# Weights in transfers of four chunks, in a ring of sixteen and then twenty slots

## The edit

Chunks 0 to 15 still come in pairs, chunks 16 to 655 in transfers of four (2 MB, 16 KB per partition), chunks 656 to 669 in pairs and the last two singly. Up to the FFN the ring has four groups of four slots. From chunk 400 on it has a fifth group, placed over gate1 and merged, whose first load waits for m_lo and x1_done. A transfer waits until the last chunk that its slots held is used.

```diff
+MORE = 4
...
+def transfers():
+    s, n = [], 0
+    while n < NCH:
+        slot = n % RAW if n < FFN0 else (n - FFN0) % (RAW + MORE)
+        size = 4 if QUADS_FROM <= n < NCH - RAW else 2 if n < NCH - 2 else 1
+        s.append((n, size, slot))
+        n += size
+    return s
+FFN0 = FIRST["up", 0]
+QUADS_FROM = RAW
+TRANSFERS = transfers()
+SLOT, USED_BY, ARRIVAL, LANDING = [], [], [], {}
+for _n, _size, _slot in TRANSFERS:
+    _pair = _slot // 2 if _n < NCH - 1 else (RAW + MORE) // 2
+    LANDING[_pair] = LANDING.get(_pair, 0) + 16
+    for _i in range(_size):
+        USED_BY.append(max((m for m, other in enumerate(SLOT) if other == _slot + _i), default=None))
+        ARRIVAL.append((_pair, LANDING[_pair]))
+    SLOT += range(_slot, _slot + _size)
...
-    raw2 = [place(f"raw2_{i}", [P, 2, CW]) for i in range(RAW // 2)]
-    raw = [raw2[i // 2][:, i % 2, :] for i in range(RAW)]
+    raw4 = [place(f"raw4_{i}", [P, 4, CW]) for i in range(RAW // 4)]
...
+    GATE1 = at["top"]
...
+    assert GATE1 + D * 4 == KV0
+    raw4.append(place(f"raw4_{RAW // 4}", [P, MORE, CW], off=GATE1))
+    raw = [raw4[i // 4][:, i % 4, :] for i in range(RAW + MORE)]
+    wlo += [place(f"wlo{RAW + i}", [P, CW], F32R, off=GATE1 + i * CW * 4) for i in range(MORE)]
...
-    raw_in = [sem(f"raw_in{i}") for i in range(RAW // 2)]
-    last_in = sem("last_in")
+    raw_in = [sem(f"raw_in{i}") for i in range((RAW + MORE) // 2 + 1)]
...
-                if n == NCH - 1:
-                    pe.wait_ge(last_in, 16)
-                else:
-                    pe.wait_ge(raw_in[n % RAW // 2], 16 * (n // RAW + 1))
+                arrived, count = ARRIVAL[n]
+                pe.wait_ge(raw_in[arrived], count)
...
-                    t = pe.matmul((S[2] if (u, q // 2) == (23, 3) else MOD[u]).ap[group, cols], cZ[:, k, :], part(raw[n % RAW], i, width), start=k < 4, stop=k >= KD - 4,
+                    t = pe.matmul((S[2] if (u, q // 2) == (23, 3) else MOD[u]).ap[group, cols], cZ[:, k, :], part(raw[SLOT[n]], i, width), start=k < 4, stop=k >= KD - 4,
-            hi, lo = whi[m % HI], wlo[n % RAW]
+            hi, lo = whi[m % HI], wlo[SLOT[n]]
...
-        for m in range(NCH // 2):
-            slot = m % (RAW // 2)
-            if 2 * m >= RAW:
-                sp.wait_ge(w_used, 2 * m - RAW + 2)
-            pair = a["weights"][:, 2 * m * CW:(2 * m + 2) * CW].rearrange("p (i n) -> p i n", i=2)
-            if m < NCH // 2 - 1:
-                sp.dma_start(raw2[slot], pair).then_inc(raw_in[slot], 16)
-            else:
-                sp.dma_start(raw2[slot][:, 0, :], pair[:, 0, :]).then_inc(raw_in[slot], 16)
-                sp.dma_start(raw2[slot][:, 1, :], pair[:, 1, :]).then_inc(last_in, 16)
+        for n, size, slot in TRANSFERS:
+            if USED_BY[n] is not None:
+                sp.wait_ge(w_used, USED_BY[n + size - 1] + 1)
+            elif slot == RAW:
+                sp.wait_ge(m_lo, 4)
+                sp.wait_ge(x1_done, 4)
+            arrived, _ = ARRIVAL[n]
+            chunks = a["weights"][:, n * CW:(n + size) * CW].rearrange("p (i n) -> p i n", i=size)
+            sp.dma_start(raw4[slot // 4][:, slot % 4:slot % 4 + size, :], chunks).then_inc(raw_in[arrived], 16)
...
-                act.wait_ge(raw_in[n % RAW // 2], 16 * (n // RAW + 1))
+                arrived, count = ARRIVAL[n]
+                act.wait_ge(raw_in[arrived], count)
-                act.copy(whi[m % HI], raw[n % RAW]).then_inc(w_hi, 1)
+                act.copy(whi[m % HI], raw[SLOT[n]]).then_inc(w_hi, 1)
...
-            dve.wait_ge(raw_in[n % RAW // 2], 16 * (n // RAW + 1))
+            arrived, count = ARRIVAL[n]
+            dve.wait_ge(raw_in[arrived], count)
-                chunk, x = raw[n % RAW][:, i * width:(i + 1) * width], xs_h[:, k:k + 1]
+                chunk, x = raw[SLOT[n]][:, i * width:(i + 1) * width], xs_h[:, k:k + 1]
...
-                dve.tensor_tensor(wlo[n % RAW], raw[n % RAW], whi[m % HI], ALU.subtract).then_inc(w_lo, 1)
+                dve.tensor_tensor(wlo[SLOT[n]], raw[SLOT[n]], whi[m % HI], ALU.subtract).then_inc(w_lo, 1)
```

## The computation

```python
mod = (silu(c) @ w_ada + b_ada).reshape(nb, 6, 1, 2048)
h = rms_norm(x, g[0]) * (1 + mod[:, 1]) + mod[:, 0]
q, k, v, p, gb, gc, hc, gl = split(h @ w_in)          # w_in 2048 x 10496
br_a = (group_map(pool(p)) * pool_scale) @ w_pool_br
br_b = (gb * causal_dwconv(gc * hc, conv_w)) @ w_conv_br
br_c = dilated_attention(q, k, v, rel_bias) @ w_attn_br
merged = sum(sigmoid(gl)[:, :, i] * branch[i] for i in range(3))
x = x + mod[:, 2] * rms_norm(merged @ w_o, g[1])
up = causal_dwconv((rms_norm(x, g[2]) * (1 + mod[:, 4]) + mod[:, 3]) @ w_up)   # 2048 x 11264
f = (gelu(up[..., :5632]) * up[..., 5632:]) @ w_down
x = x + mod[:, 5] * rms_norm(f, g[3])
```

## Where the time went without the edit

| | |
|---|---|
| median of 3 runs | 1089.48 us (1089.15 to 1093.73) |
| profiled execution, its own time | 1088.21 us |
| its span, core 3 | 1086.4 us (all cores 1083.3 to 1086.4) |
| PE busy | 969.7 us, 89% |
| DVE busy | 745.4 us, 69% |
| ACT busy | 614.9 us, 57% |
| read from HBM | 359.12 MB |

### One profiled run, no edit

One profiled execution on the slowest core, in us unless ns is written; L12 is line 12 of the kernel. 1 busy time (PEld: TensorE's weight loads), 2 busy tenths in 40 slices (PEclk: granted clock), 3 DMA queues, 4 the chain that ended last, 5 costly groups with the idle time before them and its releaser, 6 DMA issues.

```text
span 1086.4 us, 12682 instructions; the slowest of 8 cores (1083.3 to 1086.4 us)
## 1 busy us (share of the span) xinstructions
PE 969.7 (89%) x4680; PEld 613.3 (56%) x4680; DVE 745.4 (69%) x953; ACT 614.9 (57%) x828; POOL 96.2 (9%) x111
## 2 busy tenths in 40 slices
PE   4777879998889797989997898999999999999998
PEld 0135556554466464656654565666666666666664
DVE  1334443332477386848778877999999999987876
ACT  1321222113467374646664667888877888866763
POOL 2000010000200161020003200000001000000000
PEclk9968889999999998989999997999999999999999
DMA  9999999999999999999999999999999999999996
GB/s 276 336 338 340 337 338 340 336 336 339 326 339 340 320 327 342 339 326 331 344 338 332 340 340 338 333 342 340 333 336 340 341 331 342 337 335 337 343 333 238
DMA packets 51568, 361.22 MB, mean 332 GB/s; under 512 B 6779, under 2 KB 7013, under 8 KB 8031
## 3 DMA queue, kind: packets, MB, share of 16 engines
q1 hardware_dynamic: 49072, 352.88, 95.9%
q0 software_dynamic: 2432, 7.52, 2.2%
q10 hardware_dynamic: 2, 0.01, 0.0%
HBM read 359.12 MB, written 1.26 MB: 332 GB/s over the span
## 4 chain that ended last, share of the span: by engine, by line
DMA 42%; PE 38%; DVE 14%; ACT 3%; issue 2%; POOL 1%; SPq 0%; DVEq 0%; ACTq 0%
DMA raw<-in_weights 42%; DVE wlo L1707 10%; PE Y L468 8%; PE Y L470 8%; PE Y L469 8%; PE S L714 2%; ACT whi L1307 2%; DVE t L1590 2%; PE M L714 2%; PE S L468 1%; PE S L469 1%; PE S L470 1%; PE Y L730 1%; PE Y L732 1%; PE Y L731 1%
## 5 line engine op out<-in xcount | busy, mean ns | idle before, releaser
L1707 DVE TENSOR_TENSOR wlo<-raw,whi 128x1024 fp32r<-128x1024 f32 x480 | 585.1, 1261 | 165.5 <-ACT whi L1307 155.1
L1307 ACT CAST whi<-raw 128x1024 fp32r<-128x1024 f32 x480 | 488.4, 1051 | 300.7 <-DMA raw<-in_weights 273.6
L468 PE MATMUL Y<-whi,hMh 128*97 128x512 f32 x672 | 275.7, 410 | 25.5 <-DVE wlo L1707 25.0
L470 PE MATMUL Y<-wlo,hMh 128*97 128x512 f32 x672 | 266.8, 397 | 0.0
L469 PE MATMUL Y<-whi,hMl 128*97 128x512 f32 x672 | 266.6, 397 | 0.0
L468 PEld LDWEIGHTS Y<-whi,hMh 128*97 128x97 f32 x672 | 110.5, 164 | 95.6 <-DVE wlo L1707 52.9
L470 PEld LDWEIGHTS Y<-wlo,hMh 128*97 128x97 f32 x672 | 110.4, 164 | 47.2
L469 PEld LDWEIGHTS Y<-whi,hMl 128*97 128x97 f32 x672 | 110.7, 165 | 41.8 <-issue 1.3
L714 PE MATMUL M<-raw,cZ 128*32 128x512 f32 (+1 forms) x480 | 67.2, 593 | 22.2 <-DMA raw<-in_weights 22.2
L714 PE MATMUL S<-raw,cZ 128*32 128x512 f32 (+1 forms) x352 | 50.2, 618 | 12.2 <-DMA raw<-in_weights 12.2
L468 PE MATMUL Y<-whi,hWh 128*128 128x512 f32 x64 | 30.7, 480 | 26.0 <-DVE wlo L1707 26.0
(11 more groups left out here) (361 smaller groups left out, 998.9 us busy)
## 6 DMA issues: line engine op xcount, KB each, us to landing
raw<-in_weights SPq DMA_DIRECT2D x335, 1024.0 KB, 17.8
xW<-in_xW POOLq DMA_DIRECT2D x4, 1024.0 KB, 25.5
raw<-in_weights SPq DMA_DIRECT2D x2, 512.0 KB, 17.2
x<-in_xN POOLq DMA_DIRECT2D x1, 512.0 KB, 9.1
k_s<-in_k_cache POOLq DMA_DIRECT2D x1, 390.0 KB, 13.4
v_s<-in_v_cache POOLq DMA_DIRECT2D x1, 384.0 KB, 15.2
out_y<-mg SPq DMA_DIRECT2D x3, 128.0 KB, 2.3
vn<-in_w_pool_grp POOLq DMA_DIRECT2D x2, 128.0 KB, 7.7
```

What stands on the lines that cost most here:

```text
L468: pe.matmul(dst, xh, hi, start=first, stop=False, skip_group_check=True)
L470: return pe.matmul(dst, xh, lo, start=False, stop=last, skip_group_check=True)
L1307: act.copy(whi[m % HI], raw[n % RAW]).then_inc(w_hi, 1)
L1707: dve.tensor_tensor(wlo[n % RAW], raw[n % RAW], whi[m % HI], ALU.subtract).then_inc(w_lo, 1)
```

## A guess before measuring

The prediction took the weight stream through the DMA engines to bound the kernel. From 1089.5 us it took 3 us for faster bytes and added 0.5 us for dry engines, giving 1087 us, range 1078 to 1095.

## Measured

The edit saved 1.1% of the run time.

The changed kernel took 1076.59 us (median of 4 runs, 1075.65 to 1078.57), beside 1091.61 us for the kernel before (median of 4 runs, 1089.15 to 1105.82). The ratio is 0.9888, 95% interval 0.9867 to 0.9910: faster by 1.1%, about 12 us. The run of 1105.82 us was in a slower state that some executions of any kernel fall into, and the ratios leave such runs out. In two later comparisons, on two chips of the same kind, the same kernel came to 0.9915 (0.9890 to 0.9941) and 0.9950 (0.9925 to 0.9975).

A forecast was written before the change was run, and what follows sets the result against it.

The forecast's parts named there:

- The limit: Whole kernel: the weight stream bounds it, DMA engines busy nine tenths or more; only byte rate and dry engines count.
- The gain in rate: Weight queue: transfers fall from 337 to about 177, dropping half the small packets; 3 us of gain counted.
- an upper bound of 7.6 us: Weight queue: 160 fewer small packets per engine, at 47 ns each at the most, give up to 7.6 us.
- The evidence against it: Last 10 us, some 4 KB rows: 334 GB/s at share 0.97, no slower per busy time, so bytes limit, not packets.
- Running dry: Weight ring: groups of four freed one pair later shrink least margins from 4.7 and 8.2 us to about zero and 3; 0.5 us lost.
- The way to a slower time: Value and key stages: each late group leaves engines dry 1 to 2 us, six or seven times, giving 1099 us.
- The fifth group: FFN: the fifth group of slots only adds margin that the FFN does not need; no gain counted.
- The sum: Whole kernel: 1089.5 - 3 + 0.5 = 1087 us.

## Looking back

### Why the prediction missed the size of the gain

The prediction gave 1087 us, 0.2% faster, and held a change within 0.5% for the likeliest outcome (0.50, against 0.33 for faster by more than that). The kernel came out 1.1% faster. The main cause of the 1.1% is the cost of a packet on its DMA engine: half as many packets of 16 KB instead of 8 KB carry the same bytes in less time. At their quickest, two packets of 8 KB took 2 x 309 ns, one of 16 KB took 611 ns; in the mean 771.6 and 762.7. The weight queue was busy 1030.4 us instead of 1041.8 on an engine whose share is 0.99, and the spans of the cores fell with it, by 14.0 us in the mean. Side by side on one chip, where the change gained 8.4 us (ratio 0.9915), the same kernel with its rows cut back to 8 KB packets gained 1.9 us (0.9990, interval 0.9973 to 1.0008, so perhaps nothing). The gaps in memory that cut the rows cost nothing of their own: 383.8 ns for an 8 KB packet with them, 384.1 without. That is the cause shown by experiment; the durations say how. In the other direction, 4 KB packets in the kernel before cost 71 us (1.0641).

Point by point:

- The limit. That the weight stream bounds the kernel, and that only the rate of the bytes and dry engines count, was right: bytes and share stayed, the FFN (850 to 1000 us) went from 337 to 342 GB/s, and the time followed the queue.
- The gain in rate. The prediction put it at 3 us, from an upper bound of 7.6 us. This is the step that failed. It charged the data packets nothing and left the whole overhead to the small packets, at up to 47 ns each. That allowance was the 18 us left of the queue's 1042 once the 8 KB packets were put at 1024. But the 8 KB packets filled 1034 us (2680 per engine at 385.8 ns). The small ones took 9 ns, so that 160 fewer gave 1.4 us; two 8 KB packets carried 7 ns more than one of 16 KB, 9.0 us over 1280 of these. The bound itself used the fastest slice (344 GB/s) as if it were the rate of bytes alone, but that slice too was made of 8 KB packets and held their cost. The rate of a slice mixes the waiting of packets with the engine's floor; the quickest duration per packet size, 159 ns for 4 KB, 309 for 8 and 611 for 16, separates them.
- The evidence against it. The last 10 us, "some of 4 KB rows", moved 334 GB/s at a share of 0.97 and were read as evidence that small packets cost nothing. Only some 150 of the core's 256 packets of 4 KB fell into that window, 0.6 MB of its 3.3 MB, and the quick ones took 159 ns, so that two of them cost 9 ns more than one packet of 309. The window couldn't show that.
- Running dry. 0.5 us was charged to it. In the first profile of the change the slowest core's share stayed at 0.98 or more after the start, as forecast, and the work ahead of a transfer fell to 1.1 and 5.4 us at its least, about as forecast (zero and 3). The way to a slower time that the prediction held for the strongest, dry engines in the value and key stages (12 us in all), did not come: in stretches of some 50 us, every core had 0.99 or 1.00 from 54 to 350 us, in which these stages lie. In one execution on another chip engines did run dry: two cores had a granted clock of 0.78 at 460 to 520 us, and their shares fell to 0.91 and 0.93. The gain on that chip was 0.5% (0.9950) instead of 1.1%; whether those dry stretches, the chip or chance made it smaller isn't shown. The forecast took TensorE's lag from one core's trace in which the clock was 0.94 there.
- The fifth group. It "only adds margin that the FFN does not need": true for pairs (1089.78 us with it, ratio 0.9998), not for fours. Without it the changed kernel took 1083.10 us instead of 1080.66 (ratios 0.9950 and 0.9915, whose intervals overlap a little), and the DMA share was 0.90 to 0.96 at 640 to 700 us instead of 0.99 or 1.00. In an earlier execution without it, cores with a granted clock of 0.91 there kept 0.99 or 1.00: the group was needed where the clock was low. The prediction read the landings at 150 to 200 us for the narrowest margin and didn't ask for those at the stop of TensorE ahead of the FFN.
- The sum, 1087 us, lay 10 us above the measured 1076.59 us, which is 1.4 us below the lower end of the range, 1078. Of its terms, the 3 us of gain in rate should have been 11.4 by the queue's busy time in the first profiles, of which the side-by-side pair puts 8.5 on the data packets alone; by the quickest durations the term is 10.4.

The Trainium skill, DMA: Bandwidth & Descriptors, in "Why small descriptors are slow (HBM only)", states a fixed overhead of about 3 cycles per packet, and calls merging worthwhile only for descriptors of 256 bytes or less. Its example (bytes / 32 + 3 cycles), taken at the 850 MHz of its section "Where 436 GB/s comes from", gives as an estimate 154, 305 and 606 ns for 4, 8 and 16 KB. The trace agrees within 5 ns on the whole packet (159, 309, 611). On the part that decided this case it doesn't: 3 cycles would be 3.5 ns, an estimate by that page, while the quickest packets show 7 ns (2 x 309 against 611) and 9 ns (2 x 159 against 309). Nor does it agree with the 256 bytes: here, where a full queue sets the time, going from 8 to 16 KB was worth 6.5 us of 1087.

The page HBM Reference of the Trainium skill, "Specifications (TRN2)", gives about 358 GB/s for each of two cores that share a memory. At their quickest, 16 engines carry 424 GB/s in 8 KB packets and 429 in 16 KB ones (worked out from 309 and 611 ns), so by a limit of the memory alone the packets' cost would have been hidden behind it. The measured rates, 337 and 342 GB/s, lie below 358 and differ. The traces bear a limit of the memory out in part: half or more of the 8 KB packets ran at their floor, the others waited, and that waiting hardly changed per byte (77 ns above the floor on 8 KB, 152 on 16 KB). That it was the memory they waited for isn't shown.

### What to carry to other kernels

In a kernel whose DMA engines are busy at a share of 0.99, sort the packets of the trace by size and compare their quickest durations: 2 t(n) less t(2n) is the fixed cost. Here it counted from 8 to 16 KB although many packets waited longer than that: 9.0 us by the quickest durations, 5 to 11 in the queue's busy time, depending on which two profiles are compared. Make the contiguous piece per partition longer first; the number of transfers was worth little here (8 KB packets in transfers of four: 0.9990). A coarser ring frees its slots later, so look at each stop of the consumer, at its lowest granted clock, and put the spare slots there.

### What the runs showed of the hardware

- The floor of a packet (its quickest tenth): 9 ns for 4 bytes, 159 for 4 KB, 309 for 8 KB, 611 for 16 KB, the same on every core of every profile taken. The mean is another matter: 16 KB took 760.5 to 763.5 ns where the kernel before took 1089 to 1092 us, and 778 on the chip where it took 1105.70. Two 8 KB packets took 767.6 to 771.6 ns in the mean, so the saving per 16 KB lay between 4 and 11 ns from one pair of profiles to another; the 7 ns of the floor did not move.
- 4 KB packets lost twice what their floor says: 201.0 ns in the mean against 192.1 for half of an 8 KB packet on the same chip, 8.9 ns where the floors differ by 4.5. What adds the other half isn't shown; the gap of 256 bytes after every 4 KB is not ruled out.
- The granted clock at 640 to 700 us lay between 0.76 and 0.94 on the eight cores of one execution of the changed kernel, and a low clock can go with a dry ring: at 460 to 520 us one core of another execution, with 0.78, moved 298 GB/s at a share of 0.91, while six cores with 0.94 moved 317 to 332 at 0.98 to 1.00.
